# Odd attention: relative-bias transfers issued by SyncE between the weight slots instead of by ScalarE

### What does this kernel compute?

```python
def one_row(args):
    q_row, r, rs = args
    ...
    s_loc = jnp.einsum('bqhd,brkhd->bhqrk', q_row, k_band).astype(jnp.float32)
    row_bias_idx = rs + jnp.arange(kh, dtype=jnp.int32) - r + NA_ROWS - 1
    bias = rpb32[:, row_bias_idx[None, :, None], col_bias_idx[:, None, :]]
    s_loc = jnp.where(col_in[:, None, :], s_loc + bias[None], NEG_INF).reshape(b, h, GRID_W, n_loc)
    s_ctx = jnp.einsum('bqhd,bchd->bhqc', q_row, k_ctx).astype(jnp.float32)
    p = jax.nn.softmax(jnp.concatenate([s_loc, s_ctx], axis=-1), axis=-1).astype(v.dtype)
```

### What does the change do?

`load_bias` moves from ScalarE's program to SyncE's, with the same 64 transfers. The first four tiles are issued ahead of the first expert's slots 0 and 1, and the other 28 between these and slots 2 and 3, each pair of tiles after the `nm` that frees its place in the ring. SyncE's slots 2 and 3, and all behind them, are issued after the last bias tile. ScalarE no longer issues or waits for any of it.

```diff
--- before.py
+++ after.py
@@ -371,7 +371,7 @@
         def o_part(g):
             return o_sb[:, (g % 2) * N:(g % 2 + 1) * N]
 
-        def attention_act(act, s, plan, p, pt, mod_copy, split_to, load_bias, gate):
+        def attention_act(act, s, plan, p, pt, mod_copy, split_to, gate):
             pairs = 4 * plan["groups"]
             for at in range(pairs + 6):
                 if plan["even"] and att_take(at):
@@ -389,10 +389,6 @@
                         h = 2 * (at % 4)
                         ins = act.activation(sink_exp[:, g % 2, h:h + 2], sink_arg[:, g % 2, h:h + 2], ACT.Exp)
                     ins.then_inc(s["p"], 1)
-                    if not plan["even"] and at + 2 < pairs:
-
-                        load_bias(2 * at + 4)
-                        load_bias(2 * at + 5)
                 if 1 <= at <= pairs:
                     n = nkeys(plan, (at - 1) // 4)
                     act.wait_ge(s["t"], at)
@@ -500,13 +496,12 @@
             og, ou = (a[n].rearrange("o e (k p) f -> p (o e k) f", p=P) for n in ("o_w_gate", "o_w_up"))
             od = a["o_w_down"].rearrange("o e (b p) n -> p (o e b) n", p=P)
 
-            def gate_up_slots(s, turns, e, c):
-                for w in (og, ou):
-                    for half in range(2):
-                        dst = raw[:, s % RAW, :].rearrange("p (k n) -> p k n", n=N)
-                        k0 = e * KD + 4 * half
-                        fill(s, [(dst[:, k:k + 2], w[:, bass.ds(k0 + k, 2), c * N:(c + 1) * N]) for k in (0, 2)], turns)
-                        s += 1
+            def gate_up_slots(s, turns, e, c, part=(0, 1, 2, 3)):
+                for x in part:
+                    w, half = (og, ou)[x // 2], x % 2
+                    dst = raw[:, (s + x) % RAW, :].rearrange("p (k n) -> p k n", n=N)
+                    k0 = e * KD + 4 * half
+                    fill(s + x, [(dst[:, k:k + 2], w[:, bass.ds(k0 + k, 2), c * N:(c + 1) * N]) for k in (0, 2)], turns)
 
             def down_slots(s, turns, e, c):
                 for d in range(2):
@@ -524,7 +519,26 @@
                 gate_up_slots(MOE_S + 4, turn0 + CHUNKS_O - 1, e_next, 0)
                 down_slots(MOE_S + 8, turn0 + CHUNKS_O - 1, e, CHUNKS_O - 1)
 
-            gate_up_slots(MOE_S, 0, 0, 0)
+            def load_bias(u):
+
+                t, h = u // HEADS_O, u % HEADS_O
+                for r2 in range(2):
+                    row = 2 * t + r2
+                    src = bass.AP(bias_dram.tensor, (h * ROW_SHIFTS + ROWS - 1 - row) * GRID_W * P + GRID_W - 1,
+                                  [[P - 1, GRID_W], [GRID_W * P, ROWS], [1, GRID_W]])
+                    sp.dma_start(o_bias[r2 * GRID_W:(r2 + 1) * GRID_W, u % 4, :].rearrange("p (k c) -> p k c", c=GRID_W),
+                                 src).then_inc(bias_landed[u % 4], 16)
+
+            sp.wait_ge(bias["wrote"], 16)
+            sp.wait_ge(norms[3]["lo"], TILES)
+            for u in range(4):
+                load_bias(u)
+            gate_up_slots(MOE_S, 0, 0, 0, (0, 1))
+            for u in range(4, 2 * HEADS_O):
+                if u % 2 == 0:
+                    sp.wait_ge(attns[1]["nm"], u // 2 - 1)
+                load_bias(u)
+            gate_up_slots(MOE_S, 0, 0, 0, (2, 3))
             with sp.Fori(0, EXPERTS - 2) as i:
                 item_slots(i * CHUNKS_O, i)
                 next_item_slots(i * CHUNKS_O, i, i + 1)
@@ -653,16 +667,6 @@
                 act.activation(root[:, col:col + 1], ssq[:, col:col + 1], ACT.Sqrt, scale=1.0 / D,
                                bias=eps[:, 0:1]).then_inc(signal, 1)
 
-            def load_bias(u):
-
-                t, h = u // HEADS_O, u % HEADS_O
-                for r2 in range(2):
-                    row = 2 * t + r2
-                    src = bass.AP(bias_dram.tensor, (h * ROW_SHIFTS + ROWS - 1 - row) * GRID_W * P + GRID_W - 1,
-                                  [[P - 1, GRID_W], [GRID_W * P, ROWS], [1, GRID_W]])
-                    act.dma_start(o_bias[r2 * GRID_W:(r2 + 1) * GRID_W, u % 4, :].rearrange("p (k c) -> p k c", c=GRID_W),
-                                  src).then_inc(bias_landed[u % 4], 16)
-
             def load_table(func):
 
                 chain.wait()
@@ -772,7 +776,7 @@
             turned_copy(6)
             turned_copy(8)
             mod_copy(1, 7)
-            attention_act(act, attns[0], even_plan, qkv_p, qkv_pt, mod_copy, split_to, load_bias,
+            attention_act(act, attns[0], even_plan, qkv_p, qkv_pt, mod_copy, split_to,
                           lambda: gate(gates[0], f_gate, (0, 1), (2, 0)))
 
             load_table(ACT.Sqrt)
@@ -821,14 +825,8 @@
                     ins.then_inc(gemms[1]["act"], 1)
                 if n == 0:
                     norm_hi(norms[3], (2, 3), f_mod, 2)
-                if n == 3:
-
-                    act.wait_ge(bias["wrote"], 16)
-                    act.wait_ge(norms[3]["lo"], TILES)
-                    for u in range(4):
-                        load_bias(u)
                 split_to(WIN1_S + 2 * n + 4)
-            attention_act(act, attns[1], odd_plan, o_p, o_pt, mod_copy, split_to, load_bias,
+            attention_act(act, attns[1], odd_plan, o_p, o_pt, mod_copy, split_to,
                           lambda: gate(gates[3], m_gate, (0,), (2,)))
             load_table(ACT.Sqrt)
             split_to(MOE_S + 2)
```

### What did one profiled run look like?

One profiled execution on the slowest core, in us unless ns is written; L12 is line 12 of the kernel. 1 busy time (PEld: TensorE's weight loads), 2 busy tenths in 40 slices (PEclk: granted clock), 3 DMA queues, 4 the chain that ended last, 5 costly groups with the idle time before them and its releaser, 6 DMA issues.

```text
span 1968.2 us, 25700 instructions
## 1 busy us (share of the span) xinstructions
PE 1831.9 (93%) x9236; PEld 1462.0 (74%) x9236; DVE 1340.0 (68%) x1132; ACT 1096.5 (56%) x1033; POOL 80.3 (4%) x115
## 2 busy tenths in 40 slices
PE   4999988999999999878599999999999999999994
PEld 2756567788788888656478888888888888888883
DVE  2566537554654462364478888889888888988884
ACT  3234535434534351244277777777777777777773
POOL 2010003100000000030100000000000000000000
PEclk8999999999999999989599999999999999999997
DMA  9355877955365543332289999999999999999992
GB/s 351 132 230 221 308 205 237 331 190 192 129 214 186 178 155 111 118 60 70 97 304 387 369 388 363 390 374 376 385 360 392 376 375 381 365 389 357 386 376 103
DMA packets 262080, 536.86 MB, mean 273 GB/s; under 512 B 34208, under 2 KB 79440, under 8 KB 262016
## 3 DMA queue, kind: packets, MB, share of 16 engines
q1 hardware_dynamic: 236144, 502.85, 70.8%
q0 software_dynamic: 8464, 28.96, 4.3%
q10 hardware_dynamic: 17408, 4.20, 1.1%
HBM read 512.34 MB, written 23.59 MB: 272 GB/s over the span
## 4 chain that ended last, share of the span: by engine, by line
PE 87%; DVE 5%; ACT 3%; issue 2%; DMA 2%; POOL 0%; SPq 0%; ACTq 0%; POOLq 0%; DVEq 0%
PE ps L1350 25%; PE ps L1352 25%; PE ps L1351 25%; PE ps L1542 2%; PE ps L1561 2%; PE ps L1368 2%; PE ps L1768 1%; PE ps L1521 1%; DMA raw<-in_e_w_mod 1%; DVE wlo L909 1%; ACT whi L633 1%; PE ps L1576 1%; DVE neg_max L1046 1%; DVE f_mod L962 1%; PE ps L1387 1%
## 5 line engine op out<-in xcount | busy, mean ns | idle before, releaser
L909 DVE TENSOR_TENSOR wlo<-raw,whi 128x2048 fp32r<-128x2048 f32 x428 | 979.1, 2292 | 320.3 <-ACT whi L633 319.7
L633 ACT ACTIVATE whi<-raw 128x2048 fp32r<-128x2048 f32 x428 | 819.3, 1917 | 390.9 <-PE ps L1352 385.1
L1350 PE MATMUL ps<-whi,hh 128*128 128x512 f32 x1504 | 596.1, 396 | 17.6 <-DVE hl L971 6.7
L1352 PE MATMUL ps<-wlo,hh 128*128 128x512 f32 x1504 | 589.5, 392 | 0.0
L1351 PE MATMUL ps<-whi,hl 128*128 128x512 f32 x1504 | 588.5, 391 | 0.0
L1350 PEld LDWEIGHTS ps<-whi,hh 128*128 128x128 f32 x1504 | 284.6, 189 | 76.5 <-issue 14.1
L1352 PEld LDWEIGHTS ps<-wlo,hh 128*128 128x128 f32 x1504 | 284.2, 189 | 60.2
L1351 PEld LDWEIGHTS ps<-whi,hl 128*128 128x128 f32 x1504 | 284.6, 189 | 57.0
L1350 PE MATMUL ps<-whi,m_hth 128*128 128x512 f32 x448 | 177.8, 397 | 1.9 <-DVE m_htl L1300 1.9
L1352 PE MATMUL ps<-wlo,m_hth 128*128 128x512 f32 x448 | 177.8, 397 | 0.0
L1351 PE MATMUL ps<-whi,m_htl 128*128 128x512 f32 x448 | 177.6, 397 | 0.0
(11 more groups left out here) (215 smaller groups left out, 1470.3 us busy)
## 6 DMA issues: line engine op xcount, KB each, us to landing
raw<-in_o_w_gate SPq DMA_DIRECT2D x224, 512.0 KB, 5.3
raw<-in_o_w_up SPq DMA_DIRECT2D x224, 512.0 KB, 5.7
raw<-in_o_w_down SPq DMA_DIRECT2D x224, 512.0 KB, 5.1
raw<-in_e_w_mod SPq DMA_DIRECT2D x48, 512.0 KB, 9.0
raw<-in_o_w_mod SPq DMA_DIRECT2D x48, 512.0 KB, 6.3
raw<-in_e_w_gate SPq DMA_DIRECT2D x44, 512.0 KB, 3.8
raw<-in_e_w_up SPq DMA_DIRECT2D x44, 512.0 KB, 4.7
raw<-in_e_w_down SPq DMA_DIRECT2D x44, 512.0 KB, 4.3
```

Source lines behind the costliest of these rows:

```text
L633: act.activation(whi[:, n % SPLIT, :], raw[:, s % RAW, :], ACT.Copy).then_inc(hi_ready, 1)
L909: dve.tensor_tensor(wlo[:, n % SPLIT, :], raw[:, s % RAW, :], whi[:, n % SPLIT, :].bitcast(F32), ALU.subtract).then_inc(lo_ready, 1)
L1350: pe.matmul(out, lh, rh, start=start, stop=False)
L1352: return pe.matmul(out, lh, rl, start=False, stop=stop)
```

### How fast was the old version?

| | before |
|---|---|
| time, median of 3 runs | 1969.67 us |
| the profiled execution: time, span | 1970.2 us, 1968.2 us |
| busy share of PE, DVE, ACT, POOL | 93%, 68%, 56%, 4% |
| odd attention, 826 to 908 us: PE, DVE, ACT, POOL busy | 62.54, 49.14, 34.71, 20.31 us of 82.00 |
| odd attention: granted clock, DMA share, GB/s | 0.88, 0.27, 59 |
| 908 to 978 us: PE, DVE, ACT busy, granted clock | 40.90, 28.82, 21.55 us of 70.00, 0.75 |
| bias transfers (L663) | 64, one takes 581 / 637 / 1193 ns to issue (least, median, most), 2.2 / 2.4 / 3.8 us to land |
| mask on a bias tile (L570) | 32, 728 ns each |

### What was predicted before the run?

The odd attention was taken as bound by latency, with TensorE the bound behind it. 5.7 us from three groups and 1.3 us from the first made 7 us off 1969.67 us: 1962.7 us, range 1957.5 to 1968 us.

### Did it help?

Change in run time: -0.31%.

The changed kernel takes 1962.63 us (median of 7 runs, 1961.54 to 1963.62), the kernel before, in the same comparison, 1968.74 us (median of 7): ratio 0.9969, 95% interval 0.9958 to 0.9981, or 6.1 us less. Timed again later, beside other runs of the kernel before, it took 1965.81 us against 1970.11 us: ratio 0.9977 (0.9966 to 0.9988), or 4.3 us less. The prediction was 1962.7 us, 7 us less than the 1969.67 us known then. The forecast time was met, but the gain of 7 us is too large for both comparisons, most for the second.

A forecast was written before the change was run, and what follows sets the result against it.

The forecast's parts named there:

- The stage is bound by latency: Odd attention: TensorE, VectorE and ScalarE wait for each other in turn; only part of ScalarE's 11.9 us idle is on the path.
- 1.9 us a group in three groups: Groups of four pairs: late copy twice (0.71 us for TensorE), late high part once (about 1.2 us); 5.7 us in all.
- 1.3 us more in the first pairs: First group of the attention: the weight slot issued at 826.81 us now goes later than the bias transfers; 1.3 us gained.
- The sum of 7 us: Whole kernel: 5.7 us from three groups and 1.3 us from the first, passed on whole by TensorE behind the attention.
- The loop of the bias ring: Attention: VectorE's add, maximum, four issues, landing, mask; about 7.1 us for two pairs, 14.2 us a group, under the 16.5.
- The late weight slots: Slots 2 to 4 go 70 to 85 us later, near 888 us; first expert starts near 978 us, so nothing should wait.

### Why was the prediction right, and where it wasn't?

The main cause is the time that ScalarE spent on transfer issues ahead of two pieces of work that others wait for: the copy out of PSUM, and the high part of the output, which VectorE needs before it can add the next bias. The attention runs in 16 steps ("pairs" of heads, counted here from 1), four to a group, and each of the first 14 steps had four issues. Where a high part stood behind issues, twice in the attention (7th to 8th and 11th to 12th bias add), the time from one add to the next fell from 6.39 to 5.08 us, in both profiles of the changed kernel. It was 6.39 us in each kernel in which ScalarE issued the bias, and 5.07 or 5.08 us in each in which ScalarE did nothing extra in the third and fourth step of a group. When ScalarE was given the same number of issues back, into a spare tensor, the kernel took 1968.39 us, ratio 0.9997, and the gain was gone. These two stretches are worth 2.6 us. The rest of what the attention gained is the late copy in other steps and TensorE's clock, less a new wait for the bias tiles.

- *The stage is bound by latency, and what counts is ScalarE's place in the chain, not its busy time.* Borne out. Plain ScalarE work that delayed the copy by 0.60 us in the first two steps of each group cost nothing (ratio 0.9979, where the changed kernel had 0.9977 in the same comparison). In 14 steps it took back 1.8 us, with intervals that overlap, and part of that was VectorE's low part, which took 1.2 us instead of 0.69 us beside a mask of GpSimd.
- *1.9 us a group in three groups, 5.7 us; a group goes from 18.4 to 16.5 us.* Right for the group it was read from: 18.44 us became 16.49 and 16.59 us. The three together gave 4.47 us in one profile and 5.58 us in the other. As a mechanism it failed for the last group. There the step ahead of the high part issues nothing, and the time from one add to the next was 5.08 us before and after. Of the 2.06 us that this group gained in the second profile, 0.72 us was the late copy, and some 1.4 us was TensorE's clock (transposes and products of 1.94 and 1.55 us before, 1.03 and 1.02 us after), which the prediction did not price. In the first profile that clock was low again (0.91), and the group gained 0.52 us. That 5.58 us lies so near to 5.7 us is luck in part. Over the three groups the clock was at 0.90 to 0.92 before and at 1.00 in five of six groups after; whether the change caused that is open.
- *1.3 us more in the first pairs, where the bias transfers met a weight slot.* This step failed. The stretch from the first add to the fourth took 10.51 us before and 10.83 us after. The collision did go: GpSimd began on the bias tiles of the third step 4.6 us after the first maximum before, and 3.0 us after. But no bias transfer stood in the chain there. In both kernels the chain to the third add runs over the maximum, the exponentials, the scores (2.08 us in both) and the transposes (1.67 us before, 1.92 us after), and the time from the second add to the third was 6.17 us before and 6.24 us after. Moving two of the slots back ahead of the bias lost nothing (1963.40 us, ratio 0.9965).
- *The sum of 7 us.* 6.1 us in the first comparison, 4.3 us in the second. The sum was too large by the 1.3 us. That the first median, 1962.63 us, lies within 0.1 us of the forecast is luck: the kernel before took 1968.74 us there, 0.9 us less than the figure from which the 7 us were taken off. In the first pair of profiles 2.90 us come from the tail behind the last step, which the prediction had at nothing. The changed kernel took 11.09 and 12.45 us for it, and with the two slots moved back 13.85 us, where the kernel before had 13.99 us, so none of it is shown to be a gain of the change.
- *The loop of the bias ring takes 7.1 us for two steps and has room.* SyncE's issue took 617 ns, not twice ScalarE's, and the groups reached 16.5 us. But the loop was too short in the prediction. It stands in the chain twice in each profile after, and there it took 8.2 to 8.5 us from one add over four issues, landing and mask to the add two steps later. The last issue and its landing alone took 3.4 to 3.7 us (838.22 to 844.45 us in the first profile holds issues, landing and mask). VectorE waited 3.8 and 4.8 us in all for GpSimd, for which it had shown no wait before, and the step from the 8th to the 9th add grew from 2.47 to 3.22 and 3.32 us. What a shorter loop would bring was not tried.
- *The late weight slots hurt nobody.* Right, as far as seen. They went at 886.81 us, and from the output projection to the first expert it took 68.29 and 69.38 us, where it had taken 69.36 us. When SyncE let them go by a semaphore while ScalarE still issued the last tiles, the last of those landed in 9.08 us and the kernel took 1973.47 us, 3.5 us more than the kernel before.

The Trainium skill, "DMA: Bandwidth & Descriptors", section "Issuing engines are not separate DMA queues", says that DMAs of all issuing engines run on the same 16 DMA engines and interleave, and that spreading them only saves the sequencer's time, which is usually small beside the DMA. The runs agree with the first part: the tile that landed in 9.08 us was issued by ScalarE and went out beside slots that SyncE had issued. Of the second, the issue was indeed small beside the landing (0.64 and 2.4 us), and yet it counted here, since four of them stood in front of a copy on the path.

### What carries over to other kernels?

Where an engine that computes also issues transfers, look for what stands behind the issues in its program, and price only that delay, where the chain meets it: plain work that delayed ScalarE by 0.60 us was free in two of four steps, though spare transfers there weren't (1967.33 us). Check that the chain meets it in each group, as the last one here had no issues ahead of its high part. An engine with time to spare can take over the issues if its own order lets them through in time. Large transfers go well ahead of the small urgent ones or behind the last of them, not behind a semaphore that fires while they are still being issued. When a test puts a delay back, read from its trace how long it is: six activations of 0.20 us delayed the next one by 0.60 us. When a sum of a few us is checked, take a second profile of the same kernel: with the granted clock at 0.91 instead of 1.00 a stretch of 16.5 us took 1.5 us more.

### What did the runs show of the hardware?

- ScalarE's sequencer runs ahead of its engine: in the kernel before an issue began 10 ns after the exponential that stood ahead of it (836.58 and 836.57 us), and of the four issues' 2.5 us some 1.2 us showed as idle time of ScalarE. The Trainium skill, "Perfetto Trace Analysis", section "DVE / Act Engine Instruction (TENSOR_ADD, Activation, etc)", has the sequencer push an instruction into a queue and go on to the next; this trace agrees.
- TensorE's clock differs between runs of one program in the same place: 0.91 and 1.00 in the last group (18.01 and 16.47 us), 1.00 and 0.86 in the tail (11.09 and 12.45 us). The runs of the kernel before spread from 1963.93 to 1974.93 us over 35.
- A transfer of 64 KB that was issued while three slots of 1 MB went out landed in 9.08 us; the median without them was 2.4 us.
- VectorE's low part (128x512, two inputs from SBUF) took 0.69 us each time in seven of the ten profiles. In the other three it took 1.03 to 1.21 us in the six cases of nine in which a mask of GpSimd had begun 0.07 to 0.24 us ahead of it.
